# A two-layer hybrid decoder on eight cores, written anew: feature-major data, norm scales at eviction, past projected by token tiles, convolution and sample attention inside the attention

## What was changed

All of the kernel is replaced. The host hands over x feature-major, in tiles of 128 features by 512 tokens, and each weight as blocks whose rows are contiguous. x times the norm's weight goes to TensorE as bfloat16 without the root-mean-square scale; squares are summed beside the projections, and the scale is applied when results leave PSUM (folded into cos and sin for q and k). Rotary embedding reads PSUM halves crosswise instead of using a rotation matmul. All K and V weights stay in SBUF, and the past goes by in six token tiles of 512; beside each K and V projection run nine matmuls of queries with the new keys, whose maxima by block (`top`) give each query a bound that is subtracted inside the exponential. In attention the denominator is summed on VectorE and no longer by a matmul per step, the convolution's projections are spread between the steps (`conv_fill`), and the sample's attention (`sample_tensor`, `sample_vector`) is put at fixed steps. Cached pages are averaged on GpSimd (`add_pages`), 46 of 64 pairs during the past projection. Keys and values of the sample are gathered in rows of 1024 elements, 24 gathers each instead of 192. The tiles of the own tokens are three of 348 columns. Feed-forward products are scaled on VectorE and GpSimd, and PSUM banks go round in a ring of eight. The pooling windows are banded matmuls on the projected values.

```diff
-TOKT = [(0, 512), (512, 512), (1024, NC_)]
+CVT = [(12, 352), (364, 352), (716, 344)]
+FT0 = [(0, 348), (348, 348), (696, 348)]
+FT1 = [(16, 344), (360, 344), (704, 340)]
+STEPS = [(h, qi, kt) for h in range(8) for qi in range(2) for kt in range(28 + 4 * qi)]
...
-    x_own = din("x_own", [NOWN, D]); x_c = din("x_c", [NC_, D]); x_past = din("x_past", [NPAST, D])
-    w_in = din("w_in", [D, 6144]); conv_w = din("conv_w", [128, 8, 3]); w_o = din("w_o", [D, D])
+    x_ab = din("x_ab", [32, 128, 512]); x_c = din("x_c", [128, 16, 36]); x_past = din("x_past", [96, 128, 512])
+    wk_d = din("wk", [8, 128, 2048]); wq_d = din("wq", [8, 128, 2048]); wv_d = din("wv", [2, 128, 8192])
+    wc_d = din("wc", [24, 128, 2048]); wo_d = din("wo", [16, 128, 2048])
+    wgu_d = din("wgu", [176, 128, 2048]); wd_d = din("wd", [128, 128, PER * 128]); wp_d = din("wp", [4, 128, 2048])
...
-        def norm(tag, n, bank):
-            for ch in range(NCH):
-                PE.wait_ge(*nm_sq.at(tag, ch))
-                PE.matmul(PS[bank][:, 0:n], onesb[:, :], sq2[ch % 2][:, 0:n], start=(ch == 0), stop=(ch == NCH - 1)).then_inc(*nm_mm.up(tag, ch))
...
-                    PE.matmul(PS[tb][:, 0:n], prot[:, :], r_qb[:, 0:n], start=True, stop=True).then_inc(*rot_mm.up("own", i, t))
...
-        for n in range(64):
-            PE.wait_ge(*pg_ld[n % 2].at(n))
-            for h in range(8):
-                col = h * 64 + n
-                for pg in range(2):
-                    ins = PE.matmul(PS[0][:, col:col + 1], kpg[n % 2][:, pg, h * 128:(h + 1) * 128], onesb[:, 0:1], start=(pg == 0), stop=(pg == 1))
-            ins.then_inc(*kmm.up(n))
...
+        def sum_sq(n, bank):
+            PE.wait_ge(*sq_s.at(n))
+            ch = n % 16
+            PE.matmul(PS[bank][:, :], onesb[:, :], sq[n % 4][:, :], start=(ch == 0), stop=(ch == 15)).then_inc(*ss_mm.up(n))
+
+        def own_unit(u, w, t, ready=None, squares=None):
+            b = u % 2
+            if u >= 2:
+                PE.wait_ge(*rp_v.at(u - 2))
+            for ch in range(NCH):
+                if ready is not None:
+                    PE.wait_ge(*ready(ch))
+                rhs = xgC[:, ch, 0:36] if t == 2 else xgO[:, ch, 32 + 512 * t:544 + 512 * t]
+                ins = PE.matmul(PS[b][:, 0:(36 if t == 2 else 512)], w[:, ch, :], rhs, start=(ch == 0), stop=(ch == 15))
+                if squares is not None:
+                    sum_sq(squares[0] + ch, squares[1])
+            ins.then_inc(*kq_mm.up(u))
...
+            for i in range(NCH):
+                if ku is not None:
+                    insk = PE.matmul(PS[ku % 2][:, :], Wk[hk][:, i, :], xgP[tk % 2][:, i, :], start=(i == 0), stop=(i == 15))
+                if vu is not None:
+                    insv = PE.matmul(PS[2 + vu % 2][:, :], xgP[tv % 2][:, i, sub * 128:(sub + 1) * 128], Wv[half][:, i, :], start=(i == 0), stop=(i == 15))
+                if i in (1, 3, 5, 7, 8, 10, 12, 13, 15) and 0 <= w - 2 < 48:
...
+                    PE.wait_ge(*s_v.at(s - 2))
...
+                    ins = PE.matmul(PS[4 + s % 2][:, :], lhs, kb[us % 3][:, :], start=True, stop=last)
...
+        def conv_fill(c, due):
+            conv["due"] += due
+            while conv["due"] >= 1 and conv["k"] < 72:
+                k, ch = conv["k"], conv["ch"]
+                i, t = divmod(k, 3)
...
+                ins = PE.matmul(PS[4][:, 0:n], WB[i % 4][:, ch, :], xgA[:, ch, f0:f0 + n], start=(ch == 0), stop=(ch == 15))
...
+            PE.matmul(PS[b][:, lo:512], kx, QT[:, h, q0 + lo:q0 + 512], start=True, stop=False)
+            ins = PE.matmul(PS[b][:, lo:512], eall[:, kt // 2, :], BTM[:, hb2, q0 + lo:q0 + 512], start=False, stop=not diag)
...
+            PE.matmul(PS[3][:, lo:512], VV[h % 2][:, kt, :], PT[c % 4][:, lo:512], start=(kt == 0), stop=(kt == nkt - 1)).then_inc(*pv_mm.up(c))
...
+        for c in range(NST):
+            h, qi, kt = STEPS[c]
+            if c + 2 < NST:
+                scores(c + 2)
+            if c >= 20:
+                conv_fill(c, 1.5)
+            values(c)
+            if c >= 20:
+                conv_fill(c, 1.2)
...
+            sample_tensor(c)
...
+        def unit(key, i, t0, n, nch, rhs, order=range(16), ready=None):
+            KU[key] = ring["k"]
+            b = bank(bf_v.at(*key))
+            for j, ch in enumerate(order):
+                if ready is not None and ready(ch) is not None:
+                    PE.wait_ge(*ready(ch))
+                ins = PE.matmul(PS[b][:, 0:n], WB[i % 4][:, ch, :], rhs(ch, t0, n), start=(j == 0), stop=(j == nch - 1))
+            ins.then_inc(*bu_mm.up(*key))
+            WREL[i] = (bu_mm, key)
...
+        def rope(u, n, cos, sin):
+            b = u % 2
+            V.wait_ge(*kq_mm.at(u))
+            if u >= 2:
+                V.wait_ge(*ra_g.at(u - 2))
+            V.tensor_tensor(t1[b][:, 0:n], PS[b][:, 0:n], cos, ALU.mult)
+            V.tensor_tensor(t2[b][0:64, 0:n], PS[b][64:128, 0:n], sin[64:128], ALU.mult)
+            V.tensor_tensor(t2[b][64:128, 0:n], PS[b][0:64, 0:n], sin[0:64], ALU.mult).then_inc(*rp_v.up(u))
+
+        def top(s):
+            if s < len(OWN_S):
+                h, T, qt, n, _ = OWN_S[s]
+                to, c0 = qt, 12 + 2 * T
+            else:
+                u, k = divmod(s - len(OWN_S), 9)
+                t, h = divmod(u, 8)
+                to, c0, n = k, 2 * t, 512
+            V.wait_ge(*s_mm.at(s))
+            V.tensor_reduce(bmax[:, h, to, c0:c0 + n // 256], PS[4 + s % 2][:, 0:n].rearrange("p (a b) -> p a b", b=256), AX.X, ALU.max).then_inc(*s_v.up(s))
...
+                    V.wait_ge(*ac_v.at(c - 1))
+                    V.tensor_tensor(acc[qi][:, lo:512], acc[qi][:, lo:512], PT[c % 4][:, lo:512], ALU.add).then_inc(*ac_v.up(c))
...
+                        V.tensor_tensor(ft1[j % 2][:, 0:n], PS[KU[key] % 8][:, 0:n], rB[:, t0:t0 + n], ALU.mult).then_inc(*bf_v.up(*key))
...
+            ka, kb_ = kr[2 * (n % 2)], kr[2 * (n % 2) + 1]
+            G.wait_ge(*pg_ld[n % 2].at(n))
+            G.tensor_tensor(ka[:, :], ka[:, :], kb_[:, :], ALU.add).then_inc(*pa_g.up(n, 0))
+            G.wait_ge(*pa_g.at(n, 0))
+            G.tensor_tensor(ka[:, 0:512], ka[:, 0:512], ka[:, 512:1024], ALU.add).then_inc(*pa_g.up(n, 1))
+            G.wait_ge(*pa_g.at(n, 1))
+            G.tensor_tensor(ka[:, 0:256], ka[:, 0:256], ka[:, 256:512], ALU.add).then_inc(*pa_g.up(n, 2))
...
+        def load_weight(i):
+            of, n = W[i]
+            if i >= 4:
+                G.wait_ge(*WREL[i - 4][0].at(*WREL[i - 4][1]))
+            G.dma_start(out=WB[i % 4][:, :, :].rearrange("p a b -> p (a b)")[:, 0:n], in_=of).then_inc(*w_ld[i % 4].up(i))
...
+                        G.tensor_tensor(fsr[j % 2][:, 0:n], fsg[j % 2][:, 0:n], rB[:, t0:t0 + n], ALU.mult).then_inc(*sr_g.up(j))
```

More of the change, by code:

```diff
@@ new lines, in build_program, with span @@
+    acch = Z.take("acch", [128, 17], F32); rh = Z.take("rh", [128, 17], F32)
+    rm = Z.take("rm", [128, 8], F32); gm = Z.take("gm", [8, 4], F32); gmT = Z.take("gmT", [4, 8], F32)
+    rsum = Z.take("rsum", [128, 8], F32); rdn = Z.take("rdn", [128, 8], F32)
+    R0 = Z.pos
+    def span(lo, hi=400000):
+        return Span(nc, R0 + lo, min(R0 + hi, SB_END))
+    a = span(0, 65536)
+    Wk = [a.take(f"wk{i}", [128, 16, 128], BF16) for i in range(8)]
+    Wv = [a.take(f"wv{i}", [128, 16, 512], BF16) for i in range(2)]
@@ new lines, in build_program @@
+    a = span(32768, 65536)
+    Wq = [a.take(f"wq{i}", [128, 16, 128], BF16) for i in range(8)]
+    a = span(65536, 99456)
+    xgO = a.take("xgO", [128, 16, FW], BF16)
+    a = span(99456, 103808)
+    xgC = a.take("xgC", [128, 16, 128], BF16)
+    a = span(103808, 175040)
+    xst = [a.take(f"xst{i}", [128, 512], F32) for i in range(4)]
+    t1 = [a.take(f"t1{i}", [128, 512], F32) for i in range(2)]
+    t2 = [a.take(f"t2{i}", [128, 512], F32) for i in range(2)]
+    kf = [a.take(f"kf{i}", [128, 512], F32) for i in range(2)]
@@ new lines, in build_program @@
+    xg1 = a.take("xg1", [128, 16, 512], BF16)
+    kr = [a.take(f"kr{i}", [128, 1024], F32) for i in range(4)]
+    PTh = a.take("PTh", [128, 408], BF16)
+    a = span(137600, 154560)
+    xg0 = a.take("xg0", [128, 16, 512], BF16)
+    a = span(154560, 170944)
+    csP = [a.take(f"csP{i}", [128, 2, 512], F32) for i in range(2)]
+    csrP = [a.take(f"csrP{i}", [128, 2, 512], F32) for i in range(2)]
+    xgP = [xg0, xg1]
+    a = span(133504, 137600)
+    g2 = a.take("g2", [128, 9, 16], F32); top8 = a.take("top8", [128, 9, 8], F32); thr = a.take("thr", [128, 9], F32)
@@ new lines, in build_program @@
+    selb = a.take("selb", [128, 9, 16], F32); bsum = a.take("bsum", [128, 9, 16], F32); mx = a.take("mx", [128, 9], F32)
+    bias = a.take("bias", [128, 9, 18], BF16)
+    red = [a.take(f"red{i}", [128, 128], BF16) for i in range(2)]
+    Sal = a.take("Sal", [128, 8, 28], F32)
+    a = span(0, 33920)
+    xgA = a.take("xgA", [128, 16, FW], BF16)
+    a = span(33920, 65536)
```

(217 more changed lines are left out.)

2511 lines of the change are left out of this document (1342 added, 1169 removed).

## What the kernel has to compute

```python
def even_mixer(h, pos, k_past, v_past, conv_hist, w_in, conv_w, w_o):
    proj = h @ w_in                                  # 2048 -> 6144: q, k, v, gate_b, gate_c, x_conv
    q, k = rope(q, pos), rope(k, pos)
    attn = moba_attention(q, k_all, v_all, pos)      # blocks of 256 keys: own block and the 3 best by mean key
    u = gate_c * x_conv
    conv = sum(ext[:, j:j + T] * conv_w[j] for j in range(3))
    out = concatenate([attn, gate_b * conv], axis=-1) @ w_o

def odd_mixer(h, pos, pool_hist, w_pool, pool_scale):
    # windows 2, 4, 8, 16, one for each group of 512 channels
    d = (end[..., sl] - start) / cnt - hf[..., sl]
    outs.append(d @ w_pool[g])

def trunk(x, ...):
    for layer in range(2):
        x = x + mixer(rmsnorm(x, norm_mix[layer]))   # even_mixer, then odd_mixer
        x = x + (silu(h @ w_gate[layer]) * (h @ w_up[layer])) @ w_down[layer]   # h = rmsnorm(x, norm_ffn[layer])
    y = rmsnorm(x, norm_final)
```

## Baseline

| | |
|---|---|
| time, median of 3 runs (lowest to highest) | 5783.68 us (5776.21 to 5921.85) |
| profiled execution, span of its slowest core (5) | 5777.6 us |
| spans of the 8 cores | 5622.9 to 5777.6 us |
| busy: PE / DVE / ACT / POOL | 71% / 23% / 14% / 16% |
| chain that ended last | PE 68%, issue 12%, DVE 10%, DMA 6% |
| HBM read / written | 538.46 MB / 42.47 MB |
| DMA packets, of them under 512 B | 868917, 804270 |

### One profiled run, no edit

The page is one execution under the profiler, slowest core; times in us unless marked ns, Lnnn a source line. Parts: engine busy times, 40 slices in busy tenths (PEclk is TensorE's granted clock), DMA queues, the critical chain, the costliest instruction groups (busy, mean ns, idle before and its releaser), DMA issues.

```text
span 5777.6 us, 62997 instructions; the slowest of 8 cores (5622.9 to 5777.6 us)
## 1 busy us (share of the span) xinstructions
PE 4130.8 (71%) x23688; PEld 1949.3 (34%) x23688; DVE 1307.5 (23%) x3079; ACT 834.1 (14%) x1696; POOL 947.5 (16%) x932
## 2 busy tenths in 40 slices
PE   4674675668799999311122589999997189999995
PEld 2232232334322232111222334444443034444443
DVE  3324313223300000004000131211203731121114
ACT  2113112110043444100000010000001020000002
POOL 0000000001000000345666211111111011111110
PEclk7796886888886778555555689999997589999996
DMA  5243354556601000682111546777773057877862
GB/s 127 36 59 107 42 73 123 66 66 69 62 15 30 15 27 5 92 126 47 44 44 42 108 48 68 76 68 76 72 70 38 5 56 69 78 71 69 78 67 65
DMA packets 868917, 360.63 MB, mean 62 GB/s; under 512 B 804270, under 2 KB 837550, under 8 KB 861770
## 3 DMA queue, kind: packets, MB, share of 16 engines
q0 software_dynamic: 782848, 249.62, 40.4%
q1 hardware_dynamic: 85776, 106.99, 6.5%
HBM read 538.46 MB, written 42.47 MB: 101 GB/s over the span
## 4 chain that ended last, share of the span: by engine, by line
PE 68%; issue 12%; DVE 10%; DMA 6%; ACT 2%; POOL 1%; DVEq 0%; SPq 0%; another core or an unknown queue 0%; ACTq 0%; POOLq 0%
PE ps L299 49%; PE ps L451 3%; PE ps L469 3%; DMA R<-cache_k,idxP 3%; PE ps L450 2%; PE ps L470 2%; PE ps L502 1%; DVE R L761 1%; ACT sq L593 1%; PE ps L305 1%; DVE R L804 1%; DMA R<-x_past 1%; PE ps L314 1%; DVE r_t L779 1%; DVE R L1078 1%
## 5 line engine op out<-in xcount | busy, mean ns | idle before, releaser
L299 PE MATMUL ps<-R,wb 128*128 128x512 bf16 (+1 forms) x17472 | 2850.4, 322 | 103.5 <-DVE R L761 38.6
L299 PEld LDWEIGHTS ps<-R,wb 128*128 128x128 bf16 x17472 | 1342.3, 98 | 1608.6 <-issue 224.4
L1040 DVE TENSOR_TENSOR R<-ps,R 128x512 bf16<-128x512 f32 (+1 forms) x264 | 129.6, 518 | 1163.1 <-PE ps L299 1162.9
L704 ACT ACTIVATE R<-ps 128x512 bf16<-128x512 f32 (+1 forms) x672 | 322.9, 481 | 449.2 <-PE ps L451 333.9
L727 ACT ACTIVATE R<-ps 128x512 f32<-128x512 f32 (+1 forms) x264 | 121.8, 461 | 1638.1 <-PE ps L299 1279.3
L1018 DVE TENSOR_TENSOR R<-ps,R 128x512 f32<-128x512 f32 (+1 forms) x432 | 211.4, 518 | 571.3 <-PE ps L299 546.7
L1132 POOL DMA_DIRECT2D wb<-w_in x80 | 91.5, 1144 | 1407.1 <-PE ps L299 1406.2
L469 PE MATMUL ps<-R 128*128 128x512 bf16 (+1 forms) x672 | 247.4, 368 | 53.7 <-DVE R L942 51.4
L1145 POOL DMA_INDIRECT R<-cache_k,idxP x128 | 120.5, 941 | 994.5 <-DVE idxP L949 849.9
L450 PE MATMUL ps<-R 128*128 128x512 bf16 (+1 forms) x672 | 253.8, 378 | 1.1 <-DVE R L931 0.7
L451 PE MATMUL ps<-R,eall 16*128 16x512 bf16 (+1 forms) x672 | 251.5, 374 | 0.0
(11 more groups left out here) (163 smaller groups left out, 2293.6 us busy)
## 6 DMA issues: line engine op xcount, KB each, us to landing
wb<-w_gate POOLq DMA_DIRECT2D x88, 512.0 KB, 6.5
wb<-w_up POOLq DMA_DIRECT2D x88, 512.0 KB, 6.6
wb<-w_down POOLq DMA_DIRECT2D x128, 352.0 KB, 5.5
wb<-w_in POOLq DMA_DIRECT2D x80, 512.0 KB, 8.7
R<-x_past SPq DMA_DIRECT2D x24, 1024.0 KB, 6.6
xT_scr<-R SPq DMA_DIRECT2D x1, 8384.0 KB, 31.1
R<-xT_scr SPq DMA_DIRECT2D x1, 8384.0 KB, 24.3
kt_scr<-R SPq DMA_DIRECT2D x64, 128.0 KB, 3.8
```

The source lines that it names most:

```text
L299: ins = PE.matmul(PS[b][:, 0:n], wb[:, ch, :], rhs(ch, c0, n), start=(ch == 0), stop=(ch == nch - 1))
L704: S.activation(PT[c % 3][:, 0:qn], PS[c % 3][:, 0:qn], AF.Exp, scale=SCALE).then_inc(*ex_s.up(c))
```

## A guess before measuring

The prediction took the kernel as bound by TensorE in projections and by waits between stages. Its terms, 820 + 590 + 120 + 965 + 70 + 965 + 35, summed to 3565 us; it forecast 3540, between 3330 and 3840.

## On the chip

The edit saved 36.1% of the run time.

The new kernel takes 3699.4 us in its fastest run against 5776.2 us before; the ratio is 0.639, with a 95% interval of 0.630 to 0.648. (The medians of all five runs, 3768.6 and 5882.6 us, hold executions in which the cores of one die ran at a lower clock; the ratio leaves these out, and of the experiments too only undisturbed executions or dies are read.) The profiled execution has a span of 3698.4 us on its slowest core, core 1, and the eight cores lie within 9 us of each other.

The account below looks back on a forecast made before the run.

Parts of the forecast that it names:

- goes almost whole: Sample's own stage of 925 us, TensorE busy for 186: nearly all vanishes, its work hidden in attention and in the past.
- Past and own tokens: Projections and new score matmuls: 1349 us before, about 720 of matmuls and start at full clock, taken as 820.
- a start of 40: Start of the kernel, within the past and own tokens' term: 40 us.
- Convolution and attention: Attention, block choice and convolution: 991 us before, forecast 590, with a clock better without gaps but not full.
- 500 at full clock: Same stage: about 1400 matmuls of 512 columns (310 us) and the convolution (170), with the halo 500 us.
- full 170 us: Convolution's matmuls in the attention stage: they stay, at 170 us within the 500 at full clock.
- A quarter of the step's matmuls go.: Attention steps: a quarter of their matmuls vanish, leaving about 1400 of 512 columns (310 us).
- Feed-forward, 965 us a layer at most: Each feed-forward layer: 2112 triples, at most 0.46 us each, 965 us with the norm hidden, against 1006 and 1011.
- Output projection: Stage after attention: forecast 120 us.
- pooling: Stage between the feed-forward layers: from 269 us, VectorE-bound, to 70.
- end: Last stage of the kernel: from 83 us to 35.
- The way to the other side: GpSimd and semaphores hold every tile: past and attention over 1500 us more, feed-forward 400 a layer, near 5900; slower 0.02.

## Review

### Why the prediction was right, and where it missed

The forecast was 3540 us, between 3330 and 3840, and the measured 3699 us lies in it. Its terms summed to 3565, 134 less than measured, and the 25 between that and 3540 had no reason. The sum comes as near as it does partly by luck: five stages took 215 us more than their terms and the two feed-forward layers 82 less. The main cause of the gain is that TensorE no longer stands while other engines do serial work: its idle time fell from 1647 to 376 us, which is 1271 of the 2079 us gained; the other 809 are busy time. The largest single piece is the sample's attention. It was a stage of 925 us with TensorE busy for 186; put behind the attention again in its new form it takes 677 us, the attention gets 99 shorter, and the kernel takes 577 us more (4275 against 3698). So 577 us of the 925 came from hiding it, 248 from its form (925 to 677 when it stands alone), and 99 are not gained. Within the form, keys and values take 513 us less, with 48 wide gathers in place of 384 narrow ones, of which GpSimd's own share is 319 us (369 to 50); the page averages take 265 us more on GpSimd than on TensorE, which hiding covers.

- **The sample's attention "goes almost whole".** Right as to the stage. That its operations cost the attention something, 99 us, was not priced.
- **Past and own tokens, 820 us forecast, 866 measured.** The mechanism was right: matmuls back to back at a clock of 0.98, 459 of 501 us busy in the past, block maxima at 690 ns as taken. The past, 448 us of matmuls and some 100 of allowance in the forecast, took 501; the own tokens, 230 and a start of 40, took 365. The start was mis-sized: in the first 262 us TensorE waited 33.9 us for the first squares, 27.3 for scaled tiles, 15.0 for a weight and 33.6 for rotary results. How much of the old 1349 us was only the order of TensorE's instructions the kernel before shows: with rotation matmuls and transposes issued between the tiles of the next projection it reached the choice of blocks 240 us earlier. (The clock of 0.80 to 0.88 that the forecast gives the old 1349 us is that of its projections; its loads and norms ran at 0.60 to 0.71.)
- **Convolution and attention, 590 us forecast, 717 measured: the term that missed.** The step that was mis-sized is what came on top of "500 at full clock": 90 us, for the clock alone, and nothing for waits. TensorE was busy for 571 us, within what the 590 allow, and stood for 146, of which 123 are waits of the convolution's matmuls for VectorE to empty their one PSUM bank. Taking the sample's work out of the stage brought it from 717 to 618 us, and a second bank then to 542, with TensorE busy for 518 at a clock of 0.98. So the wait is shown as a cause worth 76 us without the sample's work; what a second bank would give beside it is not shown. The clock was 0.92 with the waits and the sample's work, 0.96 without that work, and 0.98 with the waits gone too.
- **The convolution, priced at its full 170 us beside the attention's matmuls.** Right in kind: put behind the attention it takes 198 us by itself, and mixed in it still adds 141 to an attention that takes 576 without it. Mixing is worth 57 us.
- **"A quarter of the step's matmuls go."** True, and worth little: with the sample's work out of the stage and the denominators on TensorE again, it was 24 us longer (642 against 618) for 103 us more of matmuls, as VectorE then evicted sooner and the clock stood at 1.00. It is not what made the old 991 us long: TensorE was busy for 903 of them, with a clock of 0.77 in the attention's 710, and for 600 in this form, which has as many matmuls of 512 columns in a step. How much of this is the clock alone is not separated.
- **Feed-forward, 965 us a layer at most, 933 and 915 measured.** Right in kind, over-priced (at the forecast's own 0.46 us the 2112 triples of a layer are 972). Three tiles of 348 columns take 0.4425 us where 512, 512 and 21 took 0.461, and layer 1 leaves 16 columns out. GpSimd's scale product there, 913 ns on average, kept up.
- **Output projection 124, pooling 95, end 48 us**, for 120, 70 and 35.
- **The way to the other side**, GpSimd and semaphores holding every tile, did not come true. GpSimd's additions cost 2.35 us for 1024 columns, and the past's stage has the same end with the page sums beside it and without.

### What to carry to other kernels

Look for stages in which TensorE stands, and give their work fixed places between the steps of a stage that is bound by matmuls; but price what it does to the engine that both use, and give filler matmuls a second PSUM bank where one is free: here one bank made TensorE wait in its order for a busy VectorE, 76 us of a stage of 618. Before anything is rewritten, see whether small matmuls that wait for another engine can be issued between the tiles of the next large one: that alone took 4% off the old kernel.

### What the runs showed of the hardware

**VectorE's additions wait for GpSimd's.** The sum in each attention step takes a median of 692 ns, but its mean is 801 ns in the new kernel and 715 with the sample's work behind, and its longest 3399. The timeline shows one such case (start, us, instruction):

```profile
917.50 2.37 POOL L1456 TENSOR_TENSOR kr<-kr,kr 128x1024 f32<-128x1024 f32 x1
918.34 4.89 DVE L1206 TENSOR_TENSOR acc<-acc,PT 128x512 f32<-128x512 f32 x3 [1.67 <-ACT PT L930]
920.01 1.54 POOL L1458 TENSOR_TENSOR kr<-kr 128x512 f32<-128x512 f32 x1
```

Three additions that take 2.1 us otherwise take 4.89 while GpSimd adds, and GpSimd's own addition of 512 columns takes 1.54 us, where it took 1.26 beside the block maxima. The Trainium skill, page "SBUF — State Buffer", section "Who interferes with whom", says that a VectorE instruction with two inputs in SBUF contends with a GpSimd instruction that reads SBUF, through a shared read interface, and that issue order decides which of the two is blocked. This trace agrees; the block maxima, which read PSUM, kept 690 ns beside the same GpSimd additions.

**On GpSimd a wide gather costs what a narrow one does.** GpSimd needed 965 ns for a gather of rows of 128 elements in the kernel before and 946 to 1145 ns for rows of 1024 in the new form. The time that the transfers themselves take is not in these figures.
